# Minima of negated scores, copies ahead of exponentials, a folded final norm, and an earlier first load

**Profiler page.** How to read it: one execution, slowest core, us unless ns; L and a number is a source line. 1 busy time by engine, 2 the same in 40 slices (tenths; PEclk the granted TensorE clock), 3 DMA queues, 4 the chain that set the end, 5 groups by cost and what they waited for, 6 DMA issues and landing times. The chain is left out here.

```text
span 3662.5 us, 57266 instructions
## 1 busy us (share of the span) xinstructions
PE 3359.4 (92%) x24193; PEld 2748.0 (75%) x24193; DVE 2023.8 (55%) x3286; ACT 1230.1 (34%) x2142; POOL 212.6 (6%) x174
## 2 busy tenths in 40 slices
PE   7988999988999999888999998979699889999998
PEld 6988888856888887656677776857578587878886
DVE  4885564564355344577546776356736545464342
ACT  4552323254333233214433222234412234333231
POOL 2323230010000000000000000000100020000000
PEclk9998998998999999999999999989799789999999
DMA  4431103101222222620122222312022003232221
GB/s 148 154 134 57 43 23 111 58 1 58 98 92 92 98 92 75 158 61 13 47 81 92 86 87 92 102 52 95 11 92 95 1 2 110 79 106 98 95 95 57
DMA packets 99462, 287.84 MB, mean 79 GB/s; under 512 B 19738, under 2 KB 23962, under 8 KB 97160
## 3 DMA queue, kind: packets, MB, share of 16 engines
q1 hardware_dynamic: 93104, 269.43, 21.6%
q10 hardware_dynamic: 6104, 14.75, 1.6%
HBM read 264.22 MB, written 19.89 MB: 78 GB/s over the span
## 5 line engine op out<-in xcount | busy, mean ns | idle before, releaser
L240 PE MATMUL acc<-h_hi,whi 128*128 128x512 f32 x1992 | 800.3, 402 | 64.8 <-DVE wlo L432 42.4
L240 PE MATMUL acc<-h_hi,wlo 128*128 128x512 f32 x1992 | 791.3, 397 | 0.0
L240 PE MATMUL acc<-h_lo,whi 128*128 128x512 f32 x1928 | 770.0, 399 | 0.0
L240 PEld LDWEIGHTS acc<-h_hi,whi 128*128 128x128 f32 x1992 | 379.1, 190 | 175.3 <-DVE wlo L432 44.7
L338 DVE TENSOR_TENSOR wlo<-wbuf,whi 128x1024 fp32r<-128x1024 f32 (+3 forms) x277 | 318.6, 1150 | 273.4 <-ACT whi L256 271.1
L240 PEld LDWEIGHTS acc<-h_hi,wlo 128*128 128x128 f32 x1992 | 379.3, 190 | 87.9
L240 PEld LDWEIGHTS acc<-h_lo,whi 128*128 128x128 f32 x1928 | 366.7, 190 | 86.1 <-issue 2.9
L256 ACT ACTIVATE whi<-wbuf 128x1024 fp32r<-128x1024 f32 (+3 forms) x277 | 274.5, 991 | 348.1 <-PE acc L240 318.3
L240 PE MATMUL acc<-arena_round,whi 128*128 128x512 f32 x736 | 236.4, 392 | 4.8 <-DVE arena_round L398 4.8
L338 DVE TENSOR_TENSOR wlo<-ahead,whi 128x1024 fp32r<-128x1024 f32 (+3 forms) x132 | 152.3, 1154 | 139.9 <-ACT whi L256 139.2
L256 ACT ACTIVATE whi<-ahead 128x1024 fp32r<-128x1024 f32 (+3 forms) x132 | 131.4, 995 | 174.1 <-PE acc L240 167.7
(11 more groups left out here) (752 smaller groups left out, 6349.4 us busy)
## 6 DMA issues: line engine op xcount, KB each, us to landing
wbuf<-in_mlp_out SPq DMA_DIRECT2D x46, 512.0 KB, 3.3
wbuf<-in_mlp_in SPq DMA_DIRECT2D x45, 512.0 KB, 3.2
wbuf<-in_w_gates SPq DMA_DIRECT2D x38, 512.0 KB, 3.3
wbuf<-in_ffn_up SPq DMA_DIRECT2D x29, 512.0 KB, 3.2
wbuf<-in_w_qkv SPq DMA_DIRECT2D x22, 512.0 KB, 3.3
rwkv_factors<-factors SPq DMA_DIRECT2D x8, 1320.0 KB, 4.6
ahead<-in_mlp_in SPq DMA_DIRECT2D x19, 512.0 KB, 3.2
wbuf<-in_w_rwkv SPq DMA_DIRECT2D x18, 512.0 KB, 5.5
```

The source lines that it names most:

```text
L240: mm = nc.tensor.matmul(acc[t % NB][:, 0:T], wt[s % ring][:, k - a, :], xt, start=(kx == 0 and q == 0), stop=(kx == job.K - 1 and q == 2))
```

**Old kernel.**

| what | before |
|---|---|
| device time, median of 3 runs | 3665.03 us (3663.76 to 3668.27) |
| the profiled execution's own time | 3664.28 us |
| span of the profile | 3662.5 us |
| TensorE (PE) busy | 3359.4 us, 92% |
| VectorE (DVE) busy | 2023.8 us, 55% |
| ScalarE (ACT) busy | 1230.1 us, 34% |
| GpSimd (POOL) busy | 212.6 us, 6% |
| mean granted TensorE clock | 0.952 of full speed |

**Computes.**

```python
# first block: two softmaxes of each head pair, subtracted
w = softmax(q1 @ k1.T * 64**-0.5 + mask) - lam * softmax(q2 @ k2.T * 64**-0.5 + mask)
o = rmsnorm(w @ v) * subln * (1 - LAMBDA_INIT)
# second block: for each of three branches
o += gate[branch] * softmax(0.125 * q @ k[branch].T + bias[branch]) @ v[branch]
# third block, at its end
x = x + jnp.square(jax.nn.relu(u @ w_mlp_in)) @ w_mlp_out
return x / sqrt(mean(x * x) + 1e-6) * g_final
```

**Modification.**

- In both attentions the scores are negated as mask or bias is added, and VectorE takes the row minimum; the exponential is taken with scale -1 and the minimum as its bias, and the separate negation goes.
- In the second attention ScalarE issues its copy of step p - 2 (and the write of a finished group) ahead of the exponentials of step p.
- The final norm becomes an `Ending` of the last chain: each tile is squared and added up as it is finished, one matmul sums over the partitions, VectorE scales six tiles and GpSimd two.
- The buffer `ahead` is allocated at the start of the program, and the first attention loads the gates' first weights into it. The program's DMA scratch is set to 8192 bytes.

```diff
@@ class Ahead @@
     def __init__(self, nc, memory):
-        self.nc, self.memory, self.loaded, self.times = nc, memory, nc.alloc_semaphore("ahead_loaded"), 0
+        self.loaded, self.times = nc.alloc_semaphore("ahead_loaded"), 0
+        self.place = memory.enter_context(nc.sbuf_tensor("ahead", [P, 8, P], F32, side="right"))
...
+class Ending:
+    def __init__(self, cols, eps, dst):
+        self.cols, self.eps, self.dst, self.inner = cols, eps, dst, None
@@ chain, sync @@
-                if ahead is not None and ahead[2] == 1:
-                    sp.dma_start(first_in[:], jobs[0].w[0, 0]).then_inc(ahead[1], 16)
...
+                if ending is not None:
+                    for k in range(8):
+                        if k in by_dve_last:
+                            sp.wait_ge(last_normed, by_dve_last.index(k) + 1)
+                        else:
+                            sp.wait_ge(last_pool, 1 if k == 3 else 2)
+                        sp.dma_start(ending.dst[:, k, :], ends_on[k]).then_inc(last_stored, 16)
+                    sp.wait_ge(last_stored, 16 * 8)
+            @block.gpsimd
+            def _(pool):
+                if ending is not None:
+                    pool.wait_ge(scale_ready, len(stat_at) + 1)
+                    pool.wait_ge(scaled, 8)
+                    for k in (3, 6):
+                        nc.gpsimd.tensor_tensor(ends_on[k], ends_on[k], scale[:], ALU.mult).then_inc(last_pool, 1)
@@ chain, tensor @@
+                if ending is not None:
+                    pe.wait_ge(summed, sum_no[S][1])
+                    nc.tensor.matmul(stat[0][:, 0:T], ones[:], sums[0][:], start=True, stop=True).then_inc(stat_ready, 1)
@@ chain, scalar: folded @@
+                    if f is ending:
+                        copy(sums[0][:] if n == 0 else sqx[n % 2][:], x, ACT.Square).then_inc(sq_done, 1)
+                        copy(x, x, ACT.Copy, scale=f.cols[:, n:n + 1]).then_inc(scaled, 1)
+                        return
@@ chain, scalar: after the slabs @@
+                if ending is not None:
+                    act.wait_ge(var_ready, len(stat_at) + 1)
+                    copy(scale[:], scale[:], ACT.Sqrt).then_inc(root_ready, 1)
@@ chain, vector: folded @@
+                    if f is ending:
+                        dve.wait_ge(sq_done, no * 8 // 7 + n + 1)
+                        if n > 0:
+                            if n > 1:
+                                dve.wait_ge(summed, no + n - 1)
+                            TT(sums[0][:], sums[0][:], sqx[n % 2][:], ALU.add).then_inc(summed, 1)
+                        return
@@ chain, vector: after the slabs @@
+                if ending is not None:
+                    no = len(stat_at) + 1
+                    dve.wait_ge(stat_ready, no)
+                    TS(scale[:], stat[0][:, 0:T], 1.0 / (8 * P), ending.eps, ALU.mult, ALU.add).then_inc(var_ready, 1)
+                    dve.wait_ge(root_ready, no)
+                    nc.vector.reciprocal(scale[:], scale[:]).then_inc(scale_ready, 1)
+                    dve.wait_ge(scale_ready, no)
+                    dve.wait_ge(scaled, 8)
+                    for k in by_dve_last:
+                        TT(ends_on[k], ends_on[k], scale[:], ALU.mult).then_inc(last_normed, 1)
@@ diff_attention @@
+                sp.dma_start(ahead.place[:], following[0, 0]).then_inc(ahead.loaded, 16)
...
-                        act.wait_ge(max_ready[e], a + 1)
-                        nc.scalar.activation(b[:, 0:n], b[:, 0:n], ACT.Exp, scale=SCALE, bias=low[e][:, a:a + 1],
+                        act.wait_ge(least_ready[e], a + 1)
+                        nc.scalar.activation(b[:, 0:n], b[:, 0:n], ACT.Exp, scale=-1.0, bias=least[e][:, a:a + 1],
...
-                                                       scale=1.0, scalar=NEG, op0=ALU.add, op1=ALU.max,
-                                                       accum_out=top[e][:, a:a + 1]).then_inc(top_ready[e], 1)
-                    for e in range(2):
-                        dve.wait_ge(top_ready[e], a + 1)
-                        TS(low[e][:, a:a + 1], top[e][:, a:a + 1], -SCALE, None, ALU.mult).then_inc(max_ready[e], 1)
+                                                       scale=-SCALE, scalar=-NEG, op0=ALU.add, op1=ALU.min,
+                                                       accum_out=least[e][:, a:a + 1]).then_inc(least_ready[e], 1)
@@ nsa_attention, scalar @@
-                        act.wait_ge(max_ready[e], p + 1)
-                        copy(b, b, ACT.Exp, bias=low[e][:, p:p + 1], accum_out=total[:, g, at:at + 1]).then_inc(exp_ready[e], 1)
+                        act.wait_ge(least_ready[e], p + 1)
+                        copy(b, b, ACT.Exp, scale=-1.0, bias=least[e][:, p:p + 1], accum_out=total[:, g, at:at + 1]).then_inc(exp_ready[e], 1)
...
-                    if p < NP:
-                        powers(p)
                     if 2 <= p < NP + 2:
                         turned_weights(p - 2)
                     if p >= 6 and (p - 6) % 3 == 2 and p - 6 < NP:
                         write((p - 6) // 3)
+                    if p < NP:
+                        powers(p)
@@ nsa_attention, vector: maxima @@
-                        nc.vector.tensor_tensor_reduce(out=pr[e][p % 3][:, 0:n], in0=ps_s[e][p % 2][:, 0:n], in1=b, scale=1.0, scalar=3 * NEG,
-                                                       op0=ALU.add, op1=ALU.max, accum_out=top[e][:, p:p + 1]).then_inc(top_ready[e], 1)
-                    for e in range(2):
-                        dve.wait_ge(top_ready[e], p + 1)
-                        TS(low[e][:, p:p + 1], top[e][:, p:p + 1], -1.0, None, ALU.mult).then_inc(max_ready[e], 1)
+                        nc.vector.tensor_tensor_reduce(out=pr[e][p % 3][:, 0:n], in0=ps_s[e][p % 2][:, 0:n], in1=b, scale=-1.0, scalar=-3 * NEG,
+                                                       op0=ALU.add, op1=ALU.min, accum_out=least[e][:, p:p + 1]).then_inc(least_ready[e], 1)
@@ third_block @@
-        jobs += mlp_jobs(xs, now, hidden, a["mlp_in_3"], a["mlp_out_3"], None)
+        jobs += mlp_jobs(xs, now, hidden, a["mlp_in_3"], a["mlp_out_3"], Ending(norms[:, LAST, :], 1e-6, out))
...
-    rmsnorm(nc, ones_ident["ones"], x, a["norm_final_3"], x, T2, 1e-6, dst=out)
@@ kernel @@
-    nc = bacc.Bacc("TRN2", target_bir_lowering=False, num_devices=1)
+    nc = bacc.Bacc("TRN2", target_bir_lowering=False, num_devices=1, dynamic_dma_scratch_size=8192)
```

More of the change, by code:

```diff
@@ L75, in makes_pair @@
     def makes_pair(self, n):
-        return self.kind in ("join", "relu2") or (self.kind == "ffn" and n % 2 == 1) or self.fold is not None
+        return self.kind in ("join", "relu2") or (self.kind == "ffn" and n % 2 == 1) or isinstance(self.fold, Fold)
 class Ahead:
     def __init__(self, nc, memory):
-        self.nc, self.memory, self.loaded, self.times = nc, memory, nc.alloc_semaphore("ahead_loaded"), 0
+        self.loaded, self.times = nc.alloc_semaphore("ahead_loaded"), 0
+        self.place = memory.enter_context(nc.sbuf_tensor("ahead", [P, 8, P], F32, side="right"))
     def take(self):
-        if self.times == 0:
-            self.place = self.memory.enter_context(self.nc.sbuf_tensor("ahead", [P, 8, P], F32, side="right"))
         self.times += 1
@@ L147, in chain @@
         fold_job[s] = slabs[s - 1][0]
+    ending = next((f for _, f in folds if isinstance(f, Ending)), None)
+    ends_on = jobs[-1].dst
+    by_dve_last = (0, 1, 2, 4, 5, 7)
     two_norms = any(f.inner is not None for f in stat_at.values())
@@ L178, in chain @@
                                 "conv_done", "gelu_done", "arrived"))
+        scaled, last_normed, last_stored = (s_.sem(n) for n in ("scaled", "last_normed", "last_stored")) if ending else (None,) * 3
+        last_pool = s_.sem("last_pool") if ending else None
         first_in = wbuf[0]
@@ L488, in _ @@
                 sp.wait_ge(arrived, 16 * len(pairs))
[L491 to L564, removed]
@@ L1533, in dve, with diff_attention @@
                                                 op0=ALU.mult, op1=ALU.mult).then_inc(self.normed, 1)
-def diff_attention(nc, c, p, o, subln, busy):
+def diff_attention(nc, c, p, o, subln, busy, ahead, following):
     SCALE = 64 ** -0.5
@@ L1556, in diff_attention @@
         wT, wTm = [s.sb("wT", [P, NJ, P]) for _ in range(2)], [s.sb("wTm", [M, P]) for _ in range(2)]
-        top, low, total = ([s.sb(n, [P, NA]) for _ in range(2)] for n in ("top", "low", "total"))
+        least, total = ([s.sb(n, [P, NA]) for _ in range(2)] for n in ("least", "total"))
         share, inv, squares, scale = (s.sb(n, [P, NA]) for n in ("share", "inv", "squares", "scale"))
@@ L1565, in diff_attention @@
             s.sem(n) for n in ("swap_ready", "sin_done", "cos_done", "rope_done", "vt_ready", "vt_copied"))
-        sc_ready, top_ready, max_ready, exp_ready = ([s.sem(n) for _ in range(2)] for n in ("sc_ready", "top_ready", "max_ready", "exp_ready"))
```

(21 more changed lines are left out.)

**Outcome.** New time over old: 0.9944, so faster.

The changed kernel takes 3645.42 us (median of 4 runs, 3644.31 to 3649.55); beside it the kernel before took 3666.65 us (4 runs, 3663.76 to 3670.62). The ratio is 0.9944, with a 95% interval of 0.9932 to 0.9957: about 21 us faster. The profiled execution took 3645.39 us, its span is 3643.5 us, the mean granted TensorE clock 0.950.

What follows compares the result with a forecast made beforehand. The prediction took four stretches to have different limits, with TensorE's own work setting the second attention's pace. End 9 + second attention 10 + first attention 3 + gates 4 = 26 us, 3665 to 3639 us, range 3626 to 3653.

Steps and rivals of the forecast that it cites:

- four terms: The predicted savings: 9 us at the end, 10 in the second attention, 3 in the first attention, 4 at the gates.
- Second attention: Second attention: copies put first no longer wait for the negated maximum; 10 of TensorE's 15 us of waiting counted as gained.
- The way to a slower kernel: Second attention: copies wait for late transposes, delay 48 exponential pairs 0.6 us each, cost 29 us; 3678 us; slower chance 0.03.
- First attention: First attention: ScalarE's 44.7 us wait for negations lies mostly off the loop; VectorE gains 0.19 us a step, 3 us.
- The end: After the last add into x: folded squares and sums, one matmul, products split over VectorE and GpSimd; ends about 9 us earlier.
- The gates: Gates' start: TensorE stands still 5.9 us, 4.2 for first weights; early load gives back 4 us, perhaps some clock loss.

**Why the total lay inside the range though three of its four terms were off.**

**Main cause.** The kernel is 21 us faster (3666.65 to 3645.42 us) chiefly because in the second attention TensorE no longer waits for ScalarE's copies of the turned weights. That stage went from 137.3 to 122.5 us in the traces. With the separate negations put back alone it took 123.6 us, so putting the copies ahead of the exponentials is worth 13.7 of the 14.8 us by itself. With the old order put back alone it took 131.1 us.

**Second attention: right in its cause, too small.** The prediction said that the copies, put ahead of the exponentials, free most of TensorE's 15.3 us of waiting, and counted 10. It was 14.8: all of the waiting went, and the stage came down to TensorE's own work (busy 126.9 of 128 us). The mis-sized term is the share of the waiting that would go, about two thirds where it was all of it. The way to a slower kernel that it named, copies that wait for late transposes and hold the exponentials back, did happen as a wait (ScalarE stood 46 us before its copies) but did not hold TensorE up. The two edits overlap: the negations' removal is worth 6.2 us under the old order and 1.1 us under the new one. With the old order and no negations TensorE waited 5.6 us for the copies; in that trace the stage also held two stretches at half clock, which kept TensorE busy 3.7 us longer.

**First attention: the failed step.** The prediction said that the negations lie off the loop of scores and row maxima, and that VectorE still gains 3 us. The first half holds: a head at full clock takes 15.13 us with them and 14.7 to 15.1 without. The second half failed: the stage went the other way, from 120.2 to 128.6 us, because the step left out TensorE's clock, which fell from 0.93 to 0.84. With the negations put back in this attention alone the kernel took 3638.82 us, 6.6 us less than with all of the change, and the stage 121.1 us at a clock of 0.92. Earlier exponentials moved one of TensorE's gaps (0.39 us) from inside the head to its end, where it became 0.38 us of waiting 0.7 us of work ahead of another of 0.61 us. There, in four traces of this code, the clock fell from 2.4 to 1.2 GHz in 10 of 28 changes from one head to the next, and such a head took 18 to 23 us in place of 15. Two matmuls whose result nobody reads, put into the second gap, kept the clock up at all seven changes of the trace (stage 117.6 us, kernel 3638.37 us); the same two put into another gap did not (130.8 us, 3644.24 us). The Trainium skill, "TensorE: Matmul & The Clock Gate", section "A second HAM failure mode: psum-queue depth-cycling", tells of another kernel, which cycles through PSUM banks and in which frequent short idle stretches between groups of matmuls make the clock swing between its two levels; the traces here agree that short gaps can do so, with gaps of 0.38 and 0.61 us. What decides whether a given pair of gaps makes the clock fall (18 of the 28 did not) stays open; with the negations, too, two falls began, each just behind the 0.39 us gap inside a head.

**The end: right in its matmuls, wrong in its tail.** The prediction counted 9 us: one matmul for sixteen (they are the trace's rows of eight), two products fewer on VectorE, and an unchanged store behind the last product. The span from the last add shrank by 5.7 us. The matmuls saved what was counted (8.85 to 1.14 us). The mis-sized term is the tail from the first product to the end: it was counted as 4.0 us of products and, as in the trace before, 3.0 us behind them, 7.0 us in all; it took 8.4 before and 10.6 after. First, eight stores of 2.1 MB in all at about 385 GB/s need 5.4 us, and they set the tail even where the products do not hold them up, so two products fewer on VectorE could not shorten it. Second, GpSimd's products ran against VectorE's: two VectorE products were stretched from 0.69 to about 1.7 us, one beside each GpSimd product (1.76 and 1.70 us), and the stores, issued in order, stood still meanwhile. With all eight products on VectorE the stretch from the last add took 16.6 in place of 18.6 us. The Trainium skill, "SBUF — State Buffer", section "Who interferes with whom", says that a VectorE instruction with two SBUF inputs contends with a GpSimd one that reads SBUF, and that the one issued later waits for the other; the trace agrees: two VectorE products of about 1.7 us, each ending about 0.5 us behind a GpSimd product.

**The gates: about right.** Counted: 4 us, for weights that lie ready. TensorE's gap ahead of the first matmul went from 5.9 to 2.5 us, 3.3 us less, and it was 2.5 us in every trace with the early load. The matmuls behind it no longer ran at half clock, which the 1.1 us of the next stage fits; but in three of the seven traces with the early load the clock still fell there, for half as long as in the kernel before (6.8 us). This part was not undone by itself.

**The sum.** 26 us were forecast and 21 measured, inside the range; the two traces differ by 19.0 us. That it came so near is in part luck. Terms too large (end, 9 for 5.7) and of the wrong sign (first attention, a gain of 3 for a loss of 8.4) were partly made up by one too small (second attention, 10 for 14.8), and by 2.7 us of scatter in the traces.

**What to carry to other kernels.**

Where an engine works for others in program order, put first what is already ready and last what waits: this one swap of issue order gave 13.7 us, and 96 instructions taken away gave 1.1 us more. When work is taken off an engine that is not the limit, look where TensorE's gaps move; two short gaps that come to lie side by side can cost more clock than the work was worth, and here two matmuls thrown into the second of them got it back. Before products are split over two engines for a faster end, see whether the stores behind them already run at the rate of the transfer.

**What the runs showed of the hardware.**

- Removing 64 VectorE instructions of 0.15 us made a stage of 120 us 8 to 20 us longer through TensorE's clock (stage 128.6, 134.2, 133.2 and 140.3 us in four traces of the same first-attention code, clock 0.84 to 0.76). The cost differs from execution to execution: one edited kernel that keeps this code ran at 3641.21 to 3656.43 us.
- The place of TensorE's idle time counted, not its sum: in a head of 15.1 us its gaps added up to 2.05 us with the negations, where none of 14 changes of heads began a fall of the clock, and to 2.04 us without them, where 10 of 28 did.
- Two products on GpSimd held up two of VectorE's by about 1 us each, so the split gained nothing. GpSimd's products of 128 x 512 took 1.70 and 1.76 us beside VectorE's at the end of the kernel, against 1.28 us for its products of the same size in the first attention.
